# Prompt attention on one core: one exponential per row, or one per score group

### What is the reference?

```python
def attend(q, k, v, bias, valid):
    s = jnp.einsum('bqhd,bkhd->bhqk', q, k).astype(jnp.float32) * SCALE + bias
    s = jnp.where(valid, s, -jnp.inf)
    p = jax.nn.softmax(s, axis=-1)
    return jnp.einsum('bhqk,bkhd->bqhd', p.astype(v.dtype), v)
```

### What does the change do?

Each row's exponential is taken in pieces, one for each score group and head: 544 instructions in place of 256. They are dealt out over the two copy places of each group (`exps_beside`); before, a whole row's exponential stood at a fixed place for each head. Each piece writes its own column of `sums`, and VectorE adds the columns at the head of an eviction, ahead of the reciprocal. A turn of any group now waits for its own pieces, where before the first turn of a job waited for the whole rows. The minimum is still that of the whole row, so a piece still waits for the last group's bias. There are 5 buffers of sums in place of 6.

```diff
--- before.py
+++ after.py
@@ -468,7 +468,7 @@
 
     A0 = counted(len(job_groups(n)) for n in range(NJOB))
     ORDER = attend_order()
-    NPT, NSX, NSM, NOS, NRAW = 3, 3, 6, 4, 4
+    NPT, NSX, NSM, NOS, NRAW = 3, 3, 5, 4, 4
 
     def by_dve(G, x):
         return x == 1 and G % 2 == 0
@@ -489,7 +489,7 @@
         sx = [m.sb(f"sx{u}", [P, 2, SEQ]) for u in range(NSX)]
         pts = [m.sb(f"pts{u}", [P, 2, 4, P]) for u in range(NPT)]
         ot = [m.sb(f"ot{u}", [P, P]) for u in range(2)]
-        sums = [m.sb(f"sums{u}", [P, 2]) for u in range(NSM)]
+        sums = [m.sb(f"sums{u}", [P, 2, 4]) for u in range(NSM)]
         os_ = [m.sb(f"os{u}", [P, P]) for u in range(NOS)]
         nm = [m.sb(f"nm{u}", [P, 2]) for u in range(NSX)]
         rc = [m.sb(f"rc{u}", [P, 2]) for u in range(2)]
@@ -505,9 +505,9 @@
         s_v = [m.sem(f"v{u}") for u in range(2)]
         s_b = [m.sem(f"bias{u}") for u in range(2)]
         s_os = [m.sem(f"o_stored{u}") for u in range(NOS)]
-        (s_pool, s_cst, s_hi, s_lo, s_sc, s_bi, s_ex, s_tr, s_ca, s_cd, s_pv, s_ot, s_to, s_rc, s_ev) = (m.sem(n) for n in (
+        (s_pool, s_cst, s_hi, s_lo, s_sc, s_bi, s_ex, s_tr, s_ca, s_cd, s_pv, s_ot, s_to, s_rc, s_ev, s_tt) = (m.sem(n) for n in (
             "pool_consts", "consts", "split_high", "split_low", "scores", "biased", "exp", "turned", "copied_act",
-            "copied_dve", "pv", "o_out", "o_turned", "recip", "evicted"))
+            "copied_dve", "pv", "o_out", "o_turned", "recip", "evicted", "totals"))
 
         def fox(p):
             return p < NPAIR // 2
@@ -633,8 +633,7 @@
                     if G >= 1:
                         copied(G - 1)
                     for e in range(2):
-                        if g == 0:
-                            pe.wait_ge(s_ex, 2 * n + e + 1)
+                        pe.wait_ge(s_ex, 2 * G + e + 1)
                         for j, kt in enumerate(tiles):
                             c = (kt - t0) * P
                             for x in range(2):
@@ -711,13 +710,24 @@
                     else:
                         nc.scalar.activation(qh[u][:, cs], raw[x % NRAW][:], ACT.Copy, scale=SCALE).then_inc(s_hi, 1)
 
-                def exps(n, e):
+                def exps(n, g, e):
                     act.wait_ge(s_bi, 2 * (A0[n + 1] - 1) + e + 1)
-                    w = len(job_tiles(n)) * P
+                    tiles = job_groups(n)[g]
+                    c = (tiles[0] - job_tiles(n)[0]) * P
+                    w = len(tiles) * P
                     if n >= NSM:
                         act.wait_ge(s_ev, n - NSM + 1)
-                    nc.scalar.activation(sx[n % NSX][:, e, :w], sx[n % NSX][:, e, :w], ACT.Exp, bias=nm[n % NSX][:, e:e + 1],
-                                         scale=-1.0, accum_out=sums[n % NSM][:, e:e + 1]).then_inc(s_ex, 1)
+                    nc.scalar.activation(sx[n % NSX][:, e, c:c + w], sx[n % NSX][:, e, c:c + w], ACT.Exp, bias=nm[n % NSX][:, e:e + 1],
+                                         scale=-1.0, accum_out=sums[n % NSM][:, e, g:g + 1]).then_inc(s_ex, 1)
+
+                def exps_beside(n, y):
+
+                    if n + 1 >= NJOB:
+                        return
+                    slots = 2 * len(job_groups(n))
+                    pieces = [(g, e) for g in range(len(job_groups(n + 1))) for e in range(2)]
+                    for g, e in pieces[-(-len(pieces) * y // slots):-(-len(pieces) * (y + 1) // slots)]:
+                        exps(n + 1, g, e)
 
                 def copy(n, g, x):
                     G = A0[n] + g
@@ -733,16 +743,13 @@
                 for x in range(8):
                     split_high(x)
                 for e in range(2):
-                    exps(0, e)
+                    exps(0, 0, e)
                 for what, n, g in ORDER:
                     if what == "turn":
-                        more = n + 1 < NJOB
                         copy(n, g, 0)
-                        if more and g == 0:
-                            exps(n + 1, 0)
+                        exps_beside(n, 2 * g)
                         copy(n, g, 1)
-                        if more and g == (0 if last_of(n, 0) else 1):
-                            exps(n + 1, 1)
+                        exps_beside(n, 2 * g + 1)
                         if last_of(n, g):
                             for x in splits_at(n):
                                 split_high(x)
@@ -804,7 +811,10 @@
                     nc.vector.tensor_copy(ot[n % 2][:], po[n % 2][:, 0:P]).then_inc(s_ot, 1)
 
                 def evict(n):
-                    nc.vector.reciprocal(rc[n % 2][:], sums[n % NSM][:]).then_inc(s_rc, 1)
+                    k = len(job_groups(n))
+                    nc.vector.tensor_reduce(rc[n % 2][:], sums[n % NSM][:, :, 0:k], AX.X, ALU.add).then_inc(s_tt, 1)
+                    dve.wait_ge(s_tt, n + 1)
+                    nc.vector.reciprocal(rc[n % 2][:], rc[n % 2][:]).then_inc(s_rc, 1)
                     dve.wait_ge(s_rc, n + 1)
                     dve.wait_ge(s_to, n + 1)
                     if n >= NOS:
```

### What does the profiler show before the change?

One profiled execution on the slowest core, in us unless ns is written; L12 is line 12 of the kernel. 1 busy time (PEld: TensorE's weight loads), 2 busy tenths in 40 slices (PEclk: granted clock), 3 DMA queues, 4 the chain that ended last, 5 costly groups with the idle time before them and its releaser, 6 DMA issues. The chain is left out here.

```text
span 3638.4 us, 58850 instructions
## 1 busy us (share of the span) xinstructions
PE 3078.1 (85%) x23798; PEld 2751.8 (76%) x23798; DVE 1500.7 (41%) x2849; ACT 1217.7 (33%) x1912; POOL 184.6 (5%) x167
## 2 busy tenths in 40 slices
PE   0499999924888877736499699999999999999998
PEld 0499999903777766613388599999999999999897
DVE  4300000044666767622244334533544544444554
ACT  3211111104666766601344222322322322322333
POOL 4200000000000000000011000100100100000100
PEclk9999999967999999967799799999999999999999
DMA  2111121114211122089454533433433433433454
GB/s 98 64 70 70 70 71 46 46 18 138 64 42 51 44 63 72 21 263 332 149 157 150 180 126 121 157 136 122 168 133 132 162 133 128 166 133 123 160 188 147
DMA packets 176501, 428.85 MB, mean 118 GB/s; under 512 B 14952, under 2 KB 100512, under 8 KB 155808
## 3 DMA queue, kind: packets, MB, share of 16 engines
q1 hardware_dynamic: 154920, 399.40, 32.7%
q10 hardware_dynamic: 21392, 26.82, 2.1%
HBM read 361.45 MB, written 64.71 MB: 117 GB/s over the span
## 5 line engine op out<-in xcount | busy, mean ns | idle before, releaser
L1601 ACT ACTIVATE ffn_wdh<-ffn_wdr 128x1024 fp32r<-128x1024 f32 x132 | 139.9, 1060 | 923.8 <-PE ffn_py L1580 923.8
L172 PE MATMUL ffn_pg<-ffn_hh,ffn_wgh 128*128 128x384 f32 (+1 forms) x1056 | 347.5, 329 | 36.0 <-DVE ffn_wgl L1671 36.0
L174 PE MATMUL ffn_pg<-ffn_hh,ffn_wgl 128*128 128x384 f32 (+1 forms) x1056 | 346.8, 328 | 0.0
L173 PE MATMUL ffn_pg<-ffn_hl,ffn_wgh 128*128 128x384 f32 (+1 forms) x1056 | 346.3, 328 | 0.0
L173 PE MATMUL ffn_pu<-ffn_hl,ffn_wgh 128*128 128x384 f32 (+1 forms) x1056 | 343.7, 326 | 0.0
L172 PE MATMUL ffn_pu<-ffn_hh,ffn_wgh 128*128 128x384 f32 (+1 forms) x1056 | 343.7, 326 | 0.0
L174 PE MATMUL ffn_pu<-ffn_hh,ffn_wgl 128*128 128x384 f32 (+1 forms) x1056 | 343.7, 326 | 0.0
L1671 DVE TENSOR_TENSOR ffn_wgl<-ffn_wgr,ffn_wgh 128x2048 fp32r<-128x2048 f32 x132 | 313.3, 2374 | 71.9 <-ACT ffn_wgh L1595 71.9
L1676 DVE TENSOR_TENSOR ffn_wdl<-ffn_wdr,ffn_wdh 128x1024 fp32r<-128x1024 f32 x132 | 161.6, 1224 | 416.3 <-ACT ffn_wdh L1601 416.3
L1579 PE MATMUL ffn_py<-ffn_wdl,ffn_ah 128*128 128x512 f32 x748 | 293.1, 392 | 0.0
L1580 PE MATMUL ffn_py<-ffn_wdh,ffn_al 128*128 128x512 f32 x748 | 293.1, 392 | 0.0
(11 more groups left out here) (203 smaller groups left out, 5982.5 us busy)
## 6 DMA issues: line engine op xcount, KB each, us to landing
ffn_wgr<-in_w_gu SPq DMA_DIRECT2D x132, 1024.0 KB, 4.8
ffn_wdr<-in_w_dn SPq DMA_DIRECT2D x132, 512.0 KB, 3.2
att_raw<-out_zT SPq DMA_DIRECT2D x64, 256.0 KB, 2.9
str_kr<-in_cache_ak SPq DMA_DIRECT2D x8, 2048.0 KB, 18.5
str_vr<-in_cache_av SPq DMA_DIRECT2D x8, 2048.0 KB, 15.5
out_zT<-prj_zo ACTq DMA_DIRECT2D x64, 224.0 KB
prj_raw<-in_w_slab SPq DMA_DIRECT2D x12, 1024.0 KB, 5.0
out_v<-prj_vo ACTq DMA_DIRECT2D x68, 128.0 KB, 1.8
```

Source lines behind the costliest of these rows:

```text
L172: nc.tensor.matmul(out, a_hi(k), b_hi(k), start=(k == 0), stop=False)
L173: nc.tensor.matmul(out, a_hi(k), b_lo(k), start=False, stop=False)
L174: last = nc.tensor.matmul(out, a_lo(k), b_hi(k), start=False, stop=(k == kk - 1))
```

### How fast was the old version?

| what | number |
|---|---|
| busy over the span: TensorE, VectorE, ScalarE | 3078.1, 1500.7, 1217.7 us |
| busy from 1100 to 1300 us (200 us): TensorE, VectorE, ScalarE | 174.96, 139.03, 135.46 us |
| busy from 1300 to 1420 us (120 us): TensorE, VectorE, ScalarE | 96.27, 85.88, 83.79 us |
| TensorE's value products waiting for the eviction, L812, 863 to 1543 us | 63.0 us, 71 times |
| TensorE's turns (weight loads) waiting for ScalarE's copies, L730, 863 to 1543 us | 60.0 us, 112 times |

### Faster or slower?

The edit hardly moved the run time (+0.27%).

The changed kernel takes 3645.41 us (median of 12 runs, 3637.46 to 3650.09); the kernel before, run beside it, 3634.24 us (12 runs, 3628.51 to 3638.83). The ratio is 1.0027, with a 95% interval of 1.0018 to 1.0036: slower by about 10 us (0.27%; the medians are 11.2 us apart). The profiled execution took 3646.5 us, its span is 3644.8 us.

A forecast was written before the change was run, and what follows sets the result against it. Only prompt attention, about 680 us, was touched, bounded by TensorE at 80 to 88% busy. A cost of 17 us less a gain of 14 made it about 3 us slower, 3638 us, expected between 3616 and 3656.

The forecast's parts named there:

- The price of the addition: At prompt attention's evictions, a 0.2 us step before the reciprocal: about 12 us in band, about 5 us in fox.
- the sum of 17: Total cost of the added step at evictions in prompt attention, band and fox together: 17 us.
- The gain of the pieces: In fox, waits for copies shrink by about 9 of 33.8 us; with shorter stalls elsewhere, perhaps 14 us.
- no gain: In band, exponentials are short; the stage's remaining 57 copy waits, 0.46 us each, were taken as plain copy latency.
- ScalarE's added work is free: On ScalarE, 288 more pieces add at most 140 us, which fits its idle time before copies; nothing counted.

### Why was the prediction nearly right on the parts and still short on the whole?

**The main cause.** The kernel became slower by 0.27%, 3645.41 us against 3634.24, because the addition of the row sums stands on the chain that TensorE waits for: scores, bias on VectorE, addition, reciprocal, division (the eviction), value products. (A job is a pair of heads and 128 queries; the 64 fox jobs, causal with rows of up to 2048 columns, come first, and the 64 band jobs, with shorter rows, after them.) What the pieces give back is less than this addition and a missing buffer cost together. Three runs lead from the kernel before to the changed one, a part at a time. With the addition alone put into the kernel before, it took 3654.2 us against 3635.22, 19.0 more. With the pieces as well and still six buffers of sums it took 3639.42, 14.8 less. With five buffers, the whole change, it took 3645.41, 6.0 more. In their traces, prompt attention from its first eviction to its last grew by 12.5 us, shrank by 10.0 and grew by 8.0. With the same addition moved into a gap of VectorE, the changed kernel took 3628.89 us, and with no addition, the rows divided by the sum of one piece only, 3626.51: both are faster than before.

**The price of the addition was right in its mechanism and near in size, with a wrong count.** The prediction took the added link from the step between reciprocal and division, 0.20 us, and the step measured 0.19 us in the steady band job (4.58 us before, 4.77 with the addition alone). It charged this to nearly all 64 band jobs and to 24 waits in the fox jobs, 12 and 5 us. But TensorE's value products wait for an eviction 71 times in the kernel before, so 47 times in band. With the addition alone these waits grew by 13.9 us, from 63.0 to 76.9, and from band's first eviction to its last the kernel took 9.6 us more (252.0 to 261.7), in place of 12. The medians put the price at 19.0 us (the addition alone) and at 16.5 (the changed kernel against the one with the addition moved); the sum of 17 lies among these figures. What the medians show beyond 13.9 us isn't placed.

**The gain of the pieces was right in size, and partly by luck.** The prediction reckoned that about 9 us of the fox jobs' waits for copies would go, and perhaps 14 us in all. Measured are 14.8 us, between the two kernels with six buffers and the addition. But the waits of TensorE's weight loads for ScalarE's copies in the fox stretch only fell from 33.8 to 30.5 us. What ended were the long ones, and stretches at a lower TensorE clock with them, which the prediction didn't have. The gain lies in the last, widest jobs of each of the four fox head pairs. From the eleventh eviction of a head pair to its fifteenth, the kernel before took 35.55 us in the one head pair in which the clock stayed up and 37.07 to 37.21 in the three in which it fell; all four kernels with pieces took 34.03 to 34.06 in every head pair. So the waits alone are worth about 6 us (estimate, four times 35.55 - 34.05) and the three falls of the clock about 5 more in this trace (estimate, three times 37.15 - 35.55); the trace with the addition alone has one fall. One such place: in the kernel before, a whole-row exponential of 2.01 us (start 1163.22 us) stood ahead of a copy, and TensorE waited 1.76 us. The timeline of TensorE and ScalarE before, there:

```profile
1163.22 2.01 ACT L719 ACTIVATE att_sx<-att_sx,att_nm 128x2048 f32<-128x2048 f32 x1
1163.40 0.71 PE L643 MATMUL att_pt<-att_eye,att_sx 64*128 64x64 f32 x16 [0.40 <-ACT att_pts L730]
1165.12 0.21 ACT L719 ACTIVATION_READ_ACCUMULATOR att_sx<-att_sx,att_nm 128x1 f32 x1
1165.21 0.60 ACT L730 ACTIVATE att_pts<-att_pt 128x512 f32<-128x512 f32 x1
1165.87 1.12 PE L643 MATMUL att_pt<-att_eye,att_sx 64*128 64x64 f32 x16 [1.76 <-ACT att_pts L730]
...
1167.39 2.81 PE L660 MATMUL att_po<-att_pts,att_vv 128*64 128x128 f32 x32
```

Behind that wait the same 16 transposes took 1.12 us in place of 0.71, and 32 value products 2.81 us, where elsewhere in the same trace they take 1.92. With pieces, the longest wait there is 0.84 us and nothing runs slow. In band the prediction expected no gain; the steady job is 0.04 us shorter (4.58 to 4.54 without the addition). The traces place this ahead of the turns of a job's second group, where TensorE idles 0.16 us in place of 0.20; why isn't settled.

**What the sum left out was the buffer.** The change also takes one of six buffers of sums away, and the prediction gave it no term. At each change of head pair, ScalarE then waits 2.4 to 2.8 us for an eviction before it may write sums (17.8 us in 7 waits), and part of this reaches TensorE: from the first eviction of a head pair to its second the changed kernel takes 0.6 us more than with six buffers at six of the 7 changes (6.19 against 5.54 at the first) and 1.3 more at the one at which TensorE's clock fell. That is 5.1 of the 8.0 us by which the stage is longer in its trace; the rest falls on two more stretches at the lower clock, and that the buffer brings these about is not shown. With six buffers the waits are gone and the kernel takes 3639.42 us, 6.0 us less. That missing term is the larger part, 6.0 of 7.4 us, of the distance between the forecast (about 3 us slower, 3638 us, likeliest within 0.2%) and the measurement.

**That ScalarE's added work is free held.** The prediction bounded it by 140 us and counted nothing for it. Its busy time in the stage (863 to 1560 us) rose from 461.0 to 534.1 us, 73 us and about half of the bound, and the run with all the pieces and no addition is faster than the kernel before. The Trainium skill ("VectorE: DVE Perf Modes", the section on the TRN2 errata) gives a ScalarE operation out of SBUF 224 cycles and one for each column, at 1.2 GHz; that is an estimate of 613 ns for 512 columns, and the trace has 715 ns, which decides. By the Trainium skill's row the step from 1280 to 1920 columns is 533 ns, an estimate too, and agrees with the 535 ns measured before.

### What carries over to other kernels?

When an instruction is split and something must join the pieces, look at where the join stands: here 0.15 us of VectorE work at each of 128 evictions cost 16.5 us on the chain (3645.41 against 3628.89 us) and nothing that could be measured in a gap earlier in the same engine's order (3626.51 us without it). A wait that the profile puts down to an engine is not proof: the row of idle weight loads that named ScalarE's copies rose from 6.5 to 59.1 us and kept 54.0 when the loss was gone, because idle time had only moved there from another row. Add up the rows of one instruction (82.4, 95.9 and 82.5 us), and take the suspect away and look at the time. And give every edit of a diff its own term in the sum, down to a buffer count.

### What was unexpected of the hardware?

Waits of under 2 us were followed by a lower TensorE clock, but not each time. The stretch from 1160 to 1170 us of the kernel before, with the wait of 1.76 us in it, has a granted clock of 0.83, part of it at the lower of the two levels, 1.2 GHz in place of 2.4 (columns of the view of stretches: the length; busy us of PE, PEld, DVE, ACT, POOL; clock, DMA share, GB/s):

```profile
1160.00:1170.00 10.00, 7.66 (x120) 6.95 (x118) 2.31 (x9) 6.89 (x10) 0.00 (x0) 0.83 0.05 15
```

The changed kernel has 1.00 there. The kernel before has the wait of 1.76 us in four places, one in each fox head pair; behind three of them the clock fell (0.88 from 950 to 960 us, 0.83 from 1160 to 1170 and from 1270 to 1280), and behind the one near 1061 us it did not. The changed kernel has its own such stretch at a change of head pair, where ScalarE had waited for sums and TensorE idled 1.63 us (a row of the stretch, and a row of the timeline):

```profile
1080.00:1090.00 10.00, 6.75 (x78) 5.47 (x78) 6.92 (x30) 6.92 (x21) 0.00 (x0) 0.83 0.58 155
1082.38 2.06 PE L659 MATMUL att_po<-att_pts,att_vv 128*64 128x128 f32 x20 [1.63 <-DVE att_os L822]
```

With six buffers of sums the same stretch has 1.00, and the same 20 value products take 1.46 us in place of 2.06, though TensorE idled 1.61 us ahead of them there too:

```profile
1080.00:1090.00 10.00, 6.77 (x106) 5.52 (x104) 6.92 (x28) 5.63 (x17) 0.00 (x0) 1.00 0.68 181
1081.79 1.46 PE L659 MATMUL att_po<-att_pts,att_vv 128*64 128x128 f32 x20 [1.61 <-DVE att_os L822]
```

So the length of the wait alone does not tell. Such stretches are few: the changed kernel idled 1.52 to 1.63 us at all 7 changes of head pair, and from 870 to 1540 us its clock fell only from 1080 to 1100 us and from 1360 to 1370. What decides whether the clock falls is not shown by these runs.
